# Expert layer: the gate table in two alternating halves with 512 KB stores, gelu values in six places, quads on a track of their own

### What is the reference?

```python
qh = (x2 @ w_q).reshape(t, PEER_HEADS, 2, PEER_QDIM // 2)
scores = jnp.einsum('thcd,hckd->thck', qh, sub_keys)
sv, si = lax.top_k(scores, PEER_TOPK)                       # 8 heads, 2 x 128 keys, the best 16
...
experts = (i1 * PEER_NKEYS + i2).reshape(t, PEER_HEADS * PEER_TOPK)
gates = jax.nn.softmax(cv, axis=-1).reshape(t, PEER_HEADS * PEER_TOPK)
act = jax.nn.gelu(jnp.einsum('tkd,td->tk', expert_u[eb], xb))
out = jnp.einsum('tk,tkd->td', act * gb, expert_v[eb])
```

### What was edited?

The unit of a table store becomes 32 tokens in place of 64; `gate_out` becomes two halves of 2 MB that take turns, so that an eviction waits for the store of two bursts ago; each burst goes out in four stores of 512 KB, whose contiguous runs in DRAM are 512 B in place of 1 KB. The planned pace of the gate iterations, `GATE`, has no pause of 18 us after every eight iterations, and its end is planned 46 us before the down half in place of 25. In the down half the gelu values get six places in place of three and are loaded one unit earlier; the quads are loaded by a track of their own, also one unit earlier.

```diff
-BURST = 64
+BURST = 32
 QUAD = 4
 RING = 3
-STORES = 2
+H_SLOTS = 6
+STORES = 4
...
-    GATE = lambda it: PICK[0] + 38.0 + (start(D0) - 25.0 - PICK[0] - 38.0 - 18.0 * (n_gates // 8)) / n_gates * it + 18.0 * (it // 8)
+    GATE = lambda it: PICK[0] + 38.0 + (start(D0) - 46.0 - PICK[0] - 38.0) / n_gates * it
+    PER_BURST, N_BURSTS = BURST // UNIT, N_DENSE // BURST
...
-        gate_out = near.at("gate_out", 0, [P, NKEY, BURST])
+        gate_out = [near.at(f"gate_out{s}", NKEY * BURST * s, [P, NKEY, BURST]) for s in range(2)]
...
                 def table_stores():
-                    for b in range(N_DENSE // BURST):
+                    for b in range(N_BURSTS):
                         for part in range(STORES):
-                            yield GATE(8 * b + 7) + 22.0 + unit * part
-                            sp.wait_ge(gate_kept, 16 * (b + 1))
+                            yield GATE(PER_BURST * (b + 1) - 1) + 22.0 + (unit if b < N_BURSTS - 1 else 2.0) * part
+                            sp.wait_ge(gate_kept, 2 * PER_BURST * (b + 1))
...
                 def hidden_loads():
                     for e in range(N_DOWN):
-                        yield start(D0 + e - 2) + 1.0
-                        s = e % 3
+                        yield start(D0 + e - (3 if e > 2 else 2)) + 1.0
                         if e == 0:
                             sp.wait_ge(gate_made, 2 * n_gates)
                             sp.wait_ge(kept_T, 2 * N_TURNS)
-                        if e >= 3:
-                            sp.wait_ge(used, D0 + e - 2)
-                            sp.wait_ge(h_scaled, e - 2)
+                        if e >= H_SLOTS:
+                            sp.wait_ge(used, D0 + e - H_SLOTS + 1)
                         sp.wait_ge(hidden_stored[e % 3], 16 * (e // 3 + 1))
-                        sp.dma_start(h[s][:, :], hidden[e]).then_inc(h_in[s], 16)
-                        if e == 0:
-                            sp.wait_ge(gate_stored, 16 * STORES * (N_DENSE // BURST))
-                        if e % 2 == 0:
-                            sp.dma_start(gt[e // 2 % 2][:, :], table[e // 2]).then_inc(g_in[e // 2 % 2], 16)
+                        sp.dma_start(h[e % H_SLOTS][:, :], hidden[e]).then_inc(h_in[e % H_SLOTS], 16)
+
+                def gate_loads():
+                    for n in range(N_DOWN // 2):
+                        yield start(D0 + 2 * n - (3 if n else 2)) + 1.5
+                        if n == 0:
+                            sp.wait_ge(gate_stored, 16 * STORES * N_BURSTS)
+                        if n >= 2:
+                            sp.wait_ge(h_scaled, 2 * n - 2)
+                        sp.dma_start(gt[n % 2][:, :], table[n]).then_inc(g_in[n % 2], 16)
...
-                        b, t0 = n // 16, 4 * (n % 16)
-                        if t0 == 0 and b >= 1:
-                            act.wait_ge(gate_stored, 16 * STORES * b)
+                        b, t0 = n // (2 * PER_BURST), 4 * (n % (2 * PER_BURST))
+                        if t0 == 0 and b >= 2:
+                            act.wait_ge(gate_stored, 16 * STORES * (b - 1))
```

More of the change, by code:

```diff
@@ L1050, in peer @@
                                                                                "gate_kept", "gate_stored"))
-    h_in, g_in = [sem(f"h_in{s}") for s in range(3)], [sem(f"g_in{s}") for s in range(2)]
+    h_in, g_in = [sem(f"h_in{s}") for s in range(H_SLOTS)], [sem(f"g_in{s}") for s in range(2)]
     h_scaled, h_hi, h_lo, summed = (sem(n) for n in ("h_scaled", "h_hi", "h_lo", "summed"))
@@ L1084, in peer @@
         rest = near.at("rest", 10240, [P, SETS, NKEY])
-        gate_out = near.at("gate_out", 0, [P, NKEY, BURST])
+        gate_out = [near.at(f"gate_out{s}", NKEY * BURST * s, [P, NKEY, BURST]) for s in range(2)]
         J, I_ = ([near.at(f"{n}{s}", 8192 + 2048 * s + o, [P, UNIT, P])[:, :, :] for s in range(RING)] for n, o in (("J", 0), ("I", 1024)))
-        h, hl = ([near.at(f"{n}{s}", 8192 + 1024 * s, [P, 2 * N_DENSE], dt) for s in range(3)] for n, dt in (("h", F32), ("hl", F32R)))
+        h, hl = ([near.at(f"{n}{s}", 8192 + 1024 * s, [P, 2 * N_DENSE], dt) for s in range(H_SLOTS)] for n, dt in (("h", F32), ("hl", F32R)))
         cand = far.at("cand", 0, [P, PH, TOPK, TOPK])[:, :, :, :]
@@ L1147, in table_stores @@
                             sp.dma_start(table.rearrange("u p (b x) -> p u b x", x=QUAD * BURST)[:, quads, b, :],
-                                         gate_out[:, part * n:(part + 1) * n, :].rearrange("p (u i) t -> p u (i t)", i=QUAD)
+                                         gate_out[b % 2][:, part * n:(part + 1) * n, :].rearrange("p (u i) t -> p u (i t)", i=QUAD)
                                          ).then_inc(gate_stored, 16)
@@ L1187, in block2_tables_in @@
                     sp.wait_ge(tables_in, 16 * len(entry["tables"]))
-                weave(weight_loads(), side_loads(), table_stores(), hidden_loads(), list_moves(), resid_load(),
+                weave(weight_loads(), side_loads(), table_stores(), hidden_loads(), gate_loads(), list_moves(), resid_load(),
                       norm.load_gain(sp, T0 - 100.0), rope.load(sp, T0 + 50.0, lambda e: e.wait_ge(used, N_UNITS)), block2_tables_in(),
@@ L1219, in down_unit @@
                     u = D0 + e
-                    s, b = u % SLOTS, e % 3
+                    s = u % SLOTS
                     final = e == N_DOWN - 1
@@ L1238, in down_unit @@
                         ch = slice(c * N_DENSE, (c + 1) * N_DENSE)
-                        for p, (w, hp) in enumerate(((hi, hh), (lo, hh), (hi, hl))):
-                            last = pe.matmul(ps[:, n, 0:N_DENSE], w[:, s, at], hp[b][:, ch], start=(e == 0 and c == 0 and p == 0),
+                        for p, (w, hp) in enumerate(((hi, hh[e % 3]), (lo, hh[e % 3]), (hi, hl[e % H_SLOTS]))):
+                            last = pe.matmul(ps[:, n, 0:N_DENSE], w[:, s, at], hp[:, ch], start=(e == 0 and c == 0 and p == 0),
                                              stop=(final and c == 1 and p == 2))
@@ L1356, in gates @@
                         act.wait_ge(gate_made, n + 1)
-                        b, t0 = n // 16, 4 * (n % 16)
-                        if t0 == 0 and b >= 1:
-                            act.wait_ge(gate_stored, 16 * STORES * b)
-                        act.copy(gate_out[:, :, t0:t0 + 4], ps[:, 4 + n % 3, :].rearrange("p (t i) -> p i t", t=4)).then_inc(gate_kept, 1)
+                        b, t0 = n // (2 * PER_BURST), 4 * (n % (2 * PER_BURST))
+                        if t0 == 0 and b >= 2:
+                            act.wait_ge(gate_stored, 16 * STORES * (b - 1))
+                        act.copy(gate_out[b % 2][:, :, t0:t0 + 4], ps[:, 4 + n % 3, :].rearrange("p (t i) -> p i t", t=4)).then_inc(gate_kept, 1)
                 def ones_j():
@@ L1384, in hidden_high @@
                             act.wait_ge(used, D0 + e - 2)
-                        act.copy(hh[e % 3][:, :], h[e % 3][:, :]).then_inc(h_hi, 1)
+                        act.copy(hh[e % 3][:, :], h[e % H_SLOTS][:, :]).then_inc(h_hi, 1)
                 def x_copies():
@@ L1533, in hidden_split @@
                             yield start(D0 + e - 1) + 0.5
-                            dve.wait_ge(h_in[e % 3], 16 * (e // 3 + 1))
+                            dve.wait_ge(h_in[e % H_SLOTS], 16 * (e // H_SLOTS + 1))
                             dve.wait_ge(g_in[e // 2 % 2], 16 * (e // 4 + 1))
                             by = gt[e // 2 % 2][:, :].rearrange("p (b i t) -> p i b t", i=QUAD, t=BURST)[:, 2 * (e % 2):2 * (e % 2) + 2, :, :]
-                            to = h[e % 3][:, :].rearrange("p (i b t) -> p i b t", i=2, t=BURST)
+                            to = h[e % H_SLOTS][:, :].rearrange("p (i b t) -> p i b t", i=2, t=BURST)
                             dve.tensor_tensor(to, to, by, ALU.mult).then_inc(h_scaled, 1)
@@ L1540, in hidden_split @@
                             dve.wait_ge(h_hi, e + 1)
-                            dve.tensor_tensor(hl[e % 3][:, :], h[e % 3][:, :], hh[e % 3][:, :].bitcast(F32), ALU.subtract).then_inc(h_lo, 1)
+                            dve.tensor_tensor(hl[e % H_SLOTS][:, :], h[e % H_SLOTS][:, :], hh[e % 3][:, :].bitcast(F32), ALU.subtract).then_inc(h_lo, 1)
                 def totals():
```

### What did one profiled run look like?

One profiled execution on the slowest core, in us unless ns is written; L12 is line 12 of the kernel. 1 busy time (PEld: TensorE's weight loads), 2 busy tenths in 40 slices (PEclk: granted clock), 3 DMA queues, 4 the chain that ended last, 5 costly groups with the idle time before them and its releaser, 6 DMA issues. The chain is left out here.

```text
span 3999.2 us, 53066 instructions
## 1 busy us (share of the span) xinstructions
PE 3857.1 (96%) x21989; PEld 3363.0 (84%) x21989; DVE 2453.9 (61%) x3730; ACT 1535.8 (38%) x2178; POOL 565.2 (14%) x405
## 2 busy tenths in 40 slices
PE   8999999999999999999999999999999999999998
PEld 7778887798999999999998887788888887688887
DVE  6433478699879776777775534765444442685443
ACT  3211345325666663323342235543222223643322
POOL 1000111101133333334321100110001110001000
PEclk9999999999999999999999999999999999999999
DMA  3345044336788999989964444233223444243232
GB/s 131 105 128 171 34 130 159 117 112 207 261 299 290 322 336 338 346 340 332 342 252 137 127 144 126 81 128 100 97 95 105 137 129 140 66 158 100 95 95 84
DMA packets 269036, 689.52 MB, mean 172 GB/s; under 512 B 19155, under 2 KB 52307, under 8 KB 251900
## 3 DMA queue, kind: packets, MB, share of 16 engines
q1 hardware_dynamic: 222716, 526.72, 38.3%
q0 software_dynamic: 36864, 134.23, 9.7%
q10 hardware_dynamic: 9216, 25.17, 1.6%
HBM read 585.11 MB, written 100.96 MB: 172 GB/s over the span
## 5 line engine op out<-in xcount | busy, mean ns | idle before, releaser
L1323 ACT CAST pe_w_high<-pe_w_raw 128x2048 fp32r<-128x2048 f32 (+1 forms) x168 | 316.3, 1883 | 530.5 <-DMA pe_w_raw<-in_peer_v_units 250.1
L1415 DVE TENSOR_TENSOR pe_w_low<-pe_w_raw,pe_w_high 128x2048 fp32r<-128x2048 f32 (+1 forms) x168 | 381.6, 2271 | 175.8 <-ACT pe_w_high L1323 175.0
L1210 PE MATMUL ps<-xn_p_high,pe_w_high 128*128 128x384 f32 (+1 forms) x1088 | 382.6, 352 | 29.6 <-DVE pe_w_low L1415 16.1
L2330 ACT CAST tail_w_high<-tail_w_raw 128x2048 fp32r<-128x2048 f32 (+3 forms) x124 | 221.4, 1790 | 441.0 <-DMA tail_w_raw<-in_w_in 144.2
L2339 DVE TENSOR_TENSOR tail_w_low<-tail_w_raw,tail_w_high 128x2048 fp32r<-128x2048 f32 (+3 forms) x124 | 266.3, 2152 | 182.9 <-ACT tail_w_high L2330 182.7
L1210 PE MATMUL ps<-xn_p_high,pe_w_low 128*128 128x384 f32 (+1 forms) x1088 | 373.1, 343 | 0.0
L1210 PE MATMUL ps<-xn_p_low,pe_w_high 128*128 128x384 f32 (+1 forms) x1088 | 372.6, 342 | 0.0
L1240 PE MATMUL ps<-pe_far_hidden_high,pe_w_high 128*128 128x384 f32 x1024 | 345.8, 338 | 18.1 <-DVE pe_near_hl L1541 12.7
L1240 PE MATMUL ps<-pe_near_hl,pe_w_high 128*128 128x384 f32 x1024 | 344.1, 336 | 0.0
L1240 PE MATMUL ps<-pe_far_hidden_high,pe_w_low 128*128 128x384 f32 x1024 | 344.0, 336 | 0.0
L1628 POOL DMA_INDIRECT home_pe_row<-in_peer_u,pe_expert x128 | 177.3, 1385 | 574.1 <-DVE pe_act L1601 378.0
(11 more groups left out here) (649 smaller groups left out, 9066.0 us busy)
## 6 DMA issues: line engine op xcount, KB each, us to landing
pe_w_raw<-in_peer_u_units SPq DMA_DIRECT2D x64, 1024.0 KB
pe_w_raw<-in_peer_v_units SPq DMA_DIRECT2D x64, 1024.0 KB
in_w_raw<-in_w_in SPq DMA_DIRECT2D x34, 1024.0 KB, 6.1
tail_w_raw<-in_w_up SPq DMA_DIRECT2D x32, 1024.0 KB, 5.4
tail_w_raw<-in_w_down SPq DMA_DIRECT2D x32, 1024.0 KB, 5.0
pe_w_raw<-in_w_in SPq DMA_DIRECT2D x28, 1024.0 KB
tail_w_raw<-in_w_in SPq DMA_DIRECT2D x28, 1024.0 KB
dram_peer_hidden<-pe_rings_r ACTq DMA_DIRECT2D x64, 384.0 KB
```

Source lines behind the costliest of these rows:

```text
L1210: last = pe.matmul(ps[:, q, 0:n], w[:, s, at], xp[:, 4 * i + c, 0:n], start=(i == 0 and c == 0 and p == 0), stop=(i == 1 and c == 3 and p ...
L1323: act.copy(ring.flat(hi, u), ring.flat(raw, u)).then_inc(w_hi, 1)
L1415: dve.tensor_tensor(ring.flat(lo, u), ring.flat(raw, u), ring.flat(hi, u).bitcast(F32), ALU.subtract).then_inc(w_lo, 1)
L2330: act.copy(hi, raw).then_inc(self.w_hi, 1)
```

### How long did it take before?

| | |
|---|---|
| time, median of 3 runs | 3999.01 us |
| profiled execution, its span | 3999.2 us |
| TensorE matmuls busy | 3857.1 us, 96% |
| VectorE, ScalarE, GpSimd busy | 2453.9, 1535.8, 565.2 us |
| HBM traffic | 585.11 MB read, 100.96 MB written, 172 GB/s over the span |
| gate evictions (L1360) | 96, from 982.7 to 1487.4 us |
| table stores (L1147) | 12 of 2048 KB, issued from 1044.6 to 1497.3 us |

### What was predicted before the run?

The prediction took TensorE to hold the expert layer, with DMA transfers close to a second bound. Gains of 8 (gate stretch), 5 (entry) and 12 us (down half) summed to 25 us: 3974 us, range 3957 to 3997.

### What happened to the run time?

Change in run time: -1.2%.

The changed kernel takes 3952.15 us (median of 4 runs, 3950.13 to 3957.06) against 4000.31 us of the kernel before (4 runs, 3995.18 to 4011.23): a ratio of 0.988, 95% interval 0.9864 to 0.9896. That is 48 us less, about twice the 25 us forecast, and under the range.

The account below looks back on a forecast made before the run.

Parts of the forecast that it names:

- Stores in small pieces delay a weight less: Gate stretch: 512 KB table stores, with a free half to write into, should delay a weight less; about 8 us of time.
- 6 us of idle as gone, about 8 us of time: Gate stretch: of TensorE's 19.9 us idle, 6 us should go, worth about 8 us, as VectorE's top-k work is not touched.
- free half: Gate stretch: a half free to write into, which with 512 KB pieces should make the stores delay a weight less.
- The even pace takes out the catch-up: Gate stretch: the even pace also removes the catch-up after each store; counted within the 8 us.
- The entry, 5 us: Entry to the down half: 6.1 us idle; the table's last store comes about 20 us earlier in the plan, gaining 5 us.
- the early quads end the wait: Down half: quads and gelu values sent one unit (8.2 us) earlier remove most of TensorE's 12.7 us wait; 12 us gained.
- "most" of 12.7 us: Down half: 10 us of TensorE's 12.7 us wait behind VectorE should go, times 1.5 is 15 us.
- less 3 us for a DMA that must now run faster: Down half: 3 us taken off the 15 us because the DMA must now run faster, leaving 12.
- An idle microsecond costs about 1.5: Down half: a disturbed 25 us window with 3.6 us idle and clock 0.93 loses 5.3 us, about 1.5 per idle microsecond.
- The other side: Gate stretch: packets doubled on full DMA engines delay weights and low halves; 4010 us; slower by over 0.5% given chance 0.08.

### Why was the prediction wrong in size and right in kind?

The forecast was 3974 us, from three terms: 8 us in the gate stretch (first gate matmul to last up matmul), 5 us at the entry to the down half, 12 us in the down half. The kernel took 3952.2 us, 48 less than before. Measured in the traces they are 20.0, 5.6 and 19.9 us. **Main cause of the outcome:** two kinds of load came too late from SyncE's queue. In the gate stretch weights stood behind the table's stores: with the change complete but each burst stored as one 2 MB piece, the stretch takes 536.8 us in place of 517.6 (537.6 before) and the kernel 3976.7 us in place of 3952.2. In the down half the quads (768 KB of gates for two units) were sent one unit too late: with the change complete but the quads sent late as before, the half takes 553.7 us in place of 534.0 and the kernel 3973.6 us.

- **Stores in small pieces delay a weight less: right, but sized at less than half.** "6 us of idle as gone, about 8 us of time" was the step that failed most; it also counted 1.33 us of time for one of idle, where the prediction itself had found 1.5. The idle time of TensorE in this stretch fell from 20.7 us (19.9 up to 1475 us, 0.8 behind it) to 8.6 us, that is by 12.1 us, and the stretch by 20.0. The 12.8 us behind ScalarE's evictions (its copies of TensorE's results) went as ScalarE's wait for weights fell from 53.8 to 21.3 us up to 1475 us; the trace of before shows the way, a cast waiting for its weight ahead of an eviction in ScalarE's program; only the 7.1 us behind low halves (the low parts of the weights, made by VectorE), where VectorE is full with the top-k work on top of the rest, stayed (7.5 after). The waits should have been counted by what ended them: the five longest waits of ScalarE for a weight, up to 9.9 us, and all seven eviction waits came behind a pair of table stores. No run separates the two ways on which a late weight reaches TensorE: with 2 MB pieces the idle time came back (22.7 us), but 17.8 of it behind low halves and 4.9 behind evictions.
- **It is the bytes put ahead of one weight load, not the size of one transfer.** The prediction spoke of 512 KB pieces. With the four pieces put in the queue one behind the other the kernel took 3975.8 us, with them planned one unit (8.2 us) apart 3952.2: a weight must be able to go between them. Spacing without cutting does not do it either: single stores of 2 MB, some 42 us apart, gave 3976.7 us. Whether the second half of `gate_out`, the "free half" of the prediction, is needed beside the small pieces was not run; ScalarE's waits for a store to free its place were only 5.3 us before and are 0.5 us after. The Trainium skill ("DMA: Bandwidth & Descriptors", Queues, rings and completion order) says that SyncE's transfers share one ring on each DMA engine and that descriptors are consumed there in ring order. The weights of these runs agree: ScalarE's wait for them is 73.9 us with the pieces in a row and 21.3 us with them apart.
- **The even pace takes out the catch-up: not shown to matter.** With the old pauses and the old end put back into the changed kernel it took 3955.9 us, 3.7 more but within the spread of the changed kernel's own runs (3950.1 to 3957.1), and the gate stretch did not change (517.7 us).
- **The entry, 5 us: right in size, its reason only in part.** Its gap went from 5.8 to 0.2 us; with the change of the down half alone it stayed 5.6 us. The prediction put this down to the last store planned some 20 us earlier. With the old plan in the changed kernel the gap was 1.9 us, so most of it went without the earlier plan. And with the earlier plan but 2 MB pieces a wait of 5.3 us stood two up units ahead of the entry instead. The gap also had a price behind it: some 2 us of slow matmuls at the start of the down half, which the table of stretches counts there.
- **In the down half the early quads end the wait: right, and complete.** The step that failed here is "most" of 12.7 us, "less 3 us for a DMA that must now run faster". All 12.7 us of TensorE's wait went, and nothing had to be taken off: the DMA share in the first 500 us of the half rose from 0.90 to 0.94 and TensorE had no idle time in them. A quad takes 9.9 us from issue to landing (median; 13.2 at most), more than the 8.2 us of a unit (48 matmuls) and less than two, so one unit more of lead covers it: VectorE waited for one quad, 3.9 us, where it had waited for 30. The gelu values' earlier load gains nothing by itself: with it and late quads the half is as long as before. Whether early quads would do without it was not run.
- **An idle microsecond costs about 1.5: right within the spread.** In the down half, with the change of that half alone, 12.7 us of idle time were worth 17.4 us (1.37); sending the quads late again in the changed kernel brought 12.4 us of idle time and cost 19.7 (1.59). In the gate stretch 12.1 us were worth 20.0 (1.65), and 14.1 us cost 19.2 with the 2 MB pieces (1.36). After the gap of 1.98 us at 1250 us, before the change, eleven matmuls of 384 columns start 0.32 us apart in place of 0.17; the granted clock of the 25 us from 1250 us reads 0.93. The Trainium skill ("TensorE: Matmul & The Clock Gate", Wait — 56ns, not 53.3ns?) gives the columns divided by 1.2 GHz as the spacing at the lower level. The trace agrees: that makes 320 ns here, an estimate from the page, against 0.32 us in the trace.
- **The other side, DMA engines too full for twice as many packets (4010 us): did not come.** In 975 to 1475 us the share rose from 0.84 to 0.92, the traffic from 298 to 314 GB/s, so that the share per byte did rise by 4%; but the weights came earlier, not later (ScalarE's wait 53.8 us before, 21.3 after).

### What carries over to other kernels?

Where bulk stores and urgent loads share one queue, cut the stores and space the pieces so that a load can go between them; here neither cutting without spacing (3975.8 us) nor spacing without cutting (3976.7 us) reached the 3952.2 us of both. When an engine waits for a transfer, compare its time to landing with the lead that it is sent with: if it is just above the lead, one step more of lead takes the whole wait away, even with the DMA engines above 0.9. And follow an eviction that is late back to what stands ahead of it in its engine's program: the culprit may be another buffer's load.

### What was not expected of the hardware?

Four stores of 512 KB in a row (1,024 runs of 512 B each) kept SyncE 9.80 us in issuing them around 1220 us (up to 8.4 us for a single one over the whole stretch), while a single store of 2 MB with the same runs was issued in 0.38 us. The issue time does not vanish with the single store: the weight load behind it took 5.52 us to issue at 1221.17 us, up to 11.8 us in the stretch, and the kernel was equally slow with both (3975.8 and 3976.7 us). And the DMA engines carried 354 GB/s at a share of 0.94 over the first 500 us of the down half with TensorE busy throughout, where 339 GB/s at 0.90 had come with 12.7 us of waits, before and after:

```profile
1525.00:2025.00 500.00, 487.23 (x2770) 484.21 (x2771) 378.30 (x298) 158.26 (x117) 188.66 (x121) 0.99 0.90 339
```

```profile
1500.00:2000.00 500.00, 500.00 (x2887) 500.00 (x2886) 394.04 (x311) 159.90 (x122) 180.39 (x124) 1.00 0.94 354
```

The columns are the span, then busy time (and instructions) of TensorE's matmuls, its weight loads, VectorE, ScalarE and GpSimd, then granted clock, DMA share and GB/s. The share alone did not tell which of the two kernels was held by transfers.
